# Gated recurrence levels: right-half queries only, two heads to a PSUM bank, one masked copy for both

### What is the reference?

```python
def gla_chunk(S, q, k, v, g):
    cum = jnp.cumsum(g, axis=2)
    inter = jnp.einsum('bhtc,bhcv->bhtv', q * jnp.exp(cum), S)
    ...
    diff = cum[:, :, :, None, :] - cum[:, :, None, :, :]
    decay = jnp.where(causal, jnp.exp(jnp.where(causal, diff, 0.0)), 0.0)
    A = jnp.einsum('bhtc,bhsc,bhtsc->bhts', q, k, decay)
    intra = jnp.einsum('bhts,bhsv->bhtv', A, v)
    ...
    return S_new, inter + intra
```

### What does the change do?

At the seven levels only the right-half columns (64 of 128) of each chunk are streamed against the chunk's 128 columns as weights. The results of heads 0 and 1 lie side by side in bank 1, those of heads 2 and 3 in bank 2, and one masked copy of 512 elements serves two heads, writing only the right-half columns of `pairT`. The counts on the semaphores follow. The diagonal stays as it was.

```diff
             def level(lv, heads):
                 if lv < GLA_LEVELS:
                     pe.wait_ge(g_l, lv + 1)
+                    half, pair = P >> (lv + 1), heads[0] // 2
+                    if lv:
+                        pe.wait_ge(g_c, 2 * lv + pair - 1)
+                    for h in heads:
+                        for c in range(TT):
+                            keys = lev[lv % 2][:, h, c * P:(c + 1) * P]
+                            late = keys.rearrange("p (b t) -> p b t", t=2 * half)[:, :, half:2 * half]
+                            x = (h % 2 * TT + c) * P // 2
+                            mm = pe.matmul(psA[:, 1 + pair, x:x + P // 2], keys, late, start=True, stop=True)
+                    mm.then_inc(g_a, 1)
+                    return
                 for h in heads:
-                    if HEADS * lv + h >= 2:
-                        pe.wait_ge(g_c, HEADS * lv + h - 1)
+                    pe.wait_ge(g_c, 2 * GLA_LEVELS + h - 1)
                     for c in range(TT):
-                        if lv < GLA_LEVELS:
-                            left = right = lev[lv % 2][:, h, c * P:(c + 1) * P]
-                        else:
-                            left, right = kk[:, h, c * P:(c + 1) * P], q_rec[:, h, c * P:(c + 1) * P]
-                        mm = pe.matmul(psA[:, 1 + h % 2, c * P:(c + 1) * P], left, right, start=True, stop=True)
+                        mm = pe.matmul(psA[:, 1 + h % 2, c * P:(c + 1) * P], kk[:, h, c * P:(c + 1) * P],
+                                       q_rec[:, h, c * P:(c + 1) * P], start=True, stop=True)
                     mm.then_inc(g_a, 1)
...
             def pairs_of(lv, heads):
+                if lv < GLA_LEVELS:
+                    half, pair = P >> (lv + 1), heads[0] // 2
+                    late = lgm[:, lv, :].bitcast(U32).rearrange("p (b t) -> p b t", t=2 * half)[:, :, half:2 * half]
+                    dve.wait_ge(g_a, 2 * lv + pair + 1)
+                    if lv:
+                        dve.wait_ge(g_c, 2 * lv + pair - 1)
+                    dst = pairT[:, 2 * pair:2 * pair + 2, :].rearrange("p h (c b t) -> p (h c) b t", c=TT, t=2 * half)
+                    dve.copy_predicated(dst[:, :, :, half:2 * half],
+                                        late.unsqueeze(1).to_broadcast([P, 2 * TT, P // (2 * half), half]),
+                                        psA[:, 1 + pair, :].rearrange("p (x b t) -> p x b t", x=2 * TT, t=half)).then_inc(g_c, 1)
+                    return
                 mask = lgm[:, lv, :].bitcast(U32).unsqueeze(1).to_broadcast([P, TT, P])
                 for h in heads:
-                    dve.wait_ge(g_a, HEADS * lv + h + 1)
-                    if lv:
-                        dve.wait_ge(g_c, HEADS * (lv - 1) + h + 1)
+                    dve.wait_ge(g_a, 2 * GLA_LEVELS + h + 1)
+                    dve.wait_ge(g_c, 2 * GLA_LEVELS - 1 + h // 2)
```

More of the change, by code:

```diff
@@ L1111, in _ @@
                     level(lv, (2, 3))
-            pe.wait_ge(g_c, HEADS * (GLA_LEVELS + 1))
+            pe.wait_ge(g_c, 2 * GLA_LEVELS + HEADS)
             pe.wait_ge(g_q, 1)
@@ L1600, in _ @@
                     act.activation(el[:, :, 0:TT], cum[:, :, P - 1:T:P], ACT.Exp).then_inc(g_x, 1)
-                    act.wait_ge(g_c, HEADS * GLA_LEVELS)
+                    act.wait_ge(g_c, 2 * GLA_LEVELS)
                     act.activation(qd, cum[:, :, 0:T], ACT.Exp).then_inc(g_x, 1)
```

### What does the profiler show before the change?

The page is one execution under the profiler, slowest core; times in us unless marked ns, Lnnn a source line. Parts: engine busy times, 40 slices in busy tenths (PEclk is TensorE's granted clock), DMA queues, the critical chain, the costliest instruction groups (busy, mean ns, idle before and its releaser), DMA issues.

```text
span 3665.2 us, 45092 instructions
## 1 busy us (share of the span) xinstructions
PE 3520.7 (96%) x16850; PEld 2855.8 (78%) x16850; DVE 2137.4 (58%) x3166; ACT 1159.4 (32%) x1560; POOL 756.4 (21%) x302
## 2 busy tenths in 40 slices
PE   8999799998999998999999989999999999998998
PEld 7776578877788887888888868878888777777886
DVE  3354647979788875454455576654444534444573
ACT  3232333333444441211112233233332334433322
POOL 3201244540000003444444500010000242122000
PEclk9987899999999999999999999999999999999999
DMA  3100123443545556445544422222222221112222
GB/s 122 58 12 35 40 92 117 145 146 122 200 163 199 177 167 227 183 183 195 204 196 183 161 74 94 96 87 96 97 97 92 89 86 52 35 67 82 94 91 92
DMA packets 143217, 435.30 MB, mean 119 GB/s; under 512 B 11376, under 2 KB 44400, under 8 KB 134768
## 3 DMA queue, kind: packets, MB, share of 16 engines
q1 hardware_dynamic: 143088, 433.50, 34.0%
HBM read 364.25 MB, written 69.21 MB: 118 GB/s over the span
## 4 chain that ended last, share of the span: by engine, by line
issue 42%; PE 41%; POOL 11%; DVE 3%; ACT 1%; DMA 1%; POOLq 0%; SPq 0%; DVEq 0%; ACTq 0%
PE ring_banks L261 12%; PE ring_banks L262 12%; PE ring_banks L263 12%; POOL vlo L809 6%; POOL wlo L796 5%; PE ring_banks L1096 1%; PE ring_banks L1383 1%; PE work_banks L1352 1%; PE work_banks L1355 1%; DMA slot<-w 1%; PE work_banks L1059 0%; PE work_banks L1370 0%; DVE xx L1928 0%; DVE xn L1934 0%; PE work_banks L1062 0%
## 5 line engine op out<-in xcount | busy, mean ns | idle before, releaser
L261 PE MATMUL ring_banks<-xx,wlo 128*128 128x512 f32 x2768 | 1100.1, 397 | 25.8 <-DVE wlo L1877 9.5
L263 PE MATMUL ring_banks<-xx,whi 128*128 128x512 f32 x2768 | 1086.3, 392 | 0.0
L262 PE MATMUL ring_banks<-xx,whi 128*128 128x512 f32 x2320 | 910.2, 392 | 0.0
L1439 ACT ACTIVATE whi<-slot 128x1024 fp32r<-128x1024 f32 x427 | 451.3, 1059 | 1037.4 <-DMA slot<-w 601.7
L796 POOL TENSOR_TENSOR wlo<-slot,whi 128x1024 fp32r<-128x1024 f32 x166 | 421.0, 2542 | 1609.3 <-ACT whi L1439 1609.1
L261 PEld LDWEIGHTS ring_banks<-xx,wlo 128*128 128x128 f32 x2768 | 525.7, 190 | 141.3 <-DVE xx L1928 13.8
L263 PEld LDWEIGHTS ring_banks<-xx,whi 128*128 128x128 f32 x2768 | 524.6, 190 | 111.9
L809 POOL TENSOR_TENSOR vlo<-v,vhi 128x1024 fp32r<-128x1024 f32 x128 | 324.1, 2563 | 955.6 <-ACT vhi L1702 955.6
L262 PEld LDWEIGHTS ring_banks<-xx,whi 128*128 128x128 f32 x2320 | 440.6, 190 | 89.4 <-issue 0.5
L1877 DVE TENSOR_TENSOR wlo<-slot,whi 128x1024 fp32r<-128x1024 f32 x261 | 318.2, 1223 | 175.9 <-ACT whi L1439 165.5
L1702 ACT ACTIVATE vhi<-v 128x1024 fp32r<-128x1024 f32 x128 | 125.0, 1048 | 556.2 <-DMA v<-v 556.2
(11 more groups left out here) (426 smaller groups left out, 4917.3 us busy)
## 6 DMA issues: line engine op xcount, KB each, us to landing
slot<-w SPq DMA_DIRECT2D x301, 512.0 KB, 3.4
slot<-u SPq DMA_DIRECT2D x128, 512.0 KB, 4.0
v<-v SPq DMA_DIRECT2D x32, 2048.0 KB, 11.6
early<-early SPq DMA_DIRECT2D x128, 256.0 KB, 4.0
gates<-stage SPq DMA_DIRECT2D x16, 2048.0 KB, 13.1
gbuf<-gates SPq DMA_DIRECT2D x32, 1024.0 KB, 4.8
ge<-early SPq DMA_DIRECT2D x32, 1024.0 KB, 7.3
hT<-xT SPq DMA_DIRECT2D x8, 256.0 KB, 6.2
```

The source lines that it names most:

```text
L261: pe.matmul(out, w[1], x[0], start=start, stop=False)
L262: pe.matmul(out, w[0], x[1], start=False, stop=False)
L263: return pe.matmul(out, w[0], x[0], start=False, stop=stop)
L1439: act.activation(whi[s % RING], slot[s % RING], ACT.Copy).then_inc(whr, 1)
```

### How fast was the old version?

| | before |
|---|---|
| time, median of 3 runs | 3659.56 us |
| lowest and highest run | 3650.95 and 3666.73 us |
| profiled execution, its own time | 3667.0 us |
| its span | 3665.2 us |
| mean granted TensorE clock | 0.971 of full speed |
| TensorE matmul busy, whole span | 3520.7 us (96%) |
| VectorE busy, whole span | 2137.4 us (58%) |
| L1096, matmuls of the levels (lev) | 224 records, first at 216.1 us, last at 317.6 us |
| L2133, masked copies | 32 operations, 218.3 to 334.4 us, median 728 ns |

### Did it help?

Run time went up by 0.54%.

| | before | after |
|---|---|---|
| time, median of 6 runs | 3656.6 us | 3678.73 us |
| lowest and highest run | 3650.95 and 3666.73 us | 3668.12 and 3681.01 us |
| ratio, after to before | | 1.0054 (1.0036 to 1.0073) |
| span of the profiled execution | 3665.2 us | 3664.8 us |
| first level matmul to the end of the last diagonal one | 118.25 us | 130.49 us |

The account below looks back on a forecast made before the run. TensorE was taken to bound the stretch of the levels, busy 97.1 of 103.2 us. About 3.4 us from matmuls and 1 to 2 us from copies, taken as 4 off 3659.6, gave 3656 us, range 3646 to 3668 us.

Parts of the forecast that it names:

- the division of the saving by a clock of 0.79: Stretch of the levels: 2.7 us saved on matmuls becomes about 3.4 us at the mean granted clock of 0.79.
- the strongest way to the other side: Levels: sparser TensorE gets the lower clock more often, eight record runs take 3.75 us, 14 us more; slower had chance 0.05.
- The saving of the matmuls: Level matmuls on TensorE: 64 columns save likelier 0.012 us a record, at most 0.019, so 2.7 us for 224 records.
- The idea that the streamed columns are hidden: Level matmuls: columns alone do not set the cost, as each record also loads 128 weight columns; at most 0.019 us saved.
- VectorE's part: Levels: VectorE loses 14 copies of 0.73 us, 10 us in all, but nearly all of that is slack.
- a copy that leaves the chain in three steps: Three levels in steps without filler: a copy holding up the next matmuls goes, at most 3 x 0.64, about 1 to 2 us.
- the 3.4 us for the matmuls: Level matmuls on TensorE: the saving for 224 records at a clock of 0.79, with 5.3 us as the bound.
- That the stretch reaches the end: Behind the levels the chain runs on through TensorE, so the gain reaches the kernel's end: 3659.6 less 4 us.

Follow-up runs that it names:

- the second trace of the change: The changed kernel run once more with nothing altered, traced again; measured 3678.56 us, ratio 1.0045 to the kernel before.

### Why was the prediction wrong?

It forecast 3656 us, about 4 us faster, in a range of 3646 to 3668 us; the kernel came out at 3678.73 us against 3656.6 us, slower by 0.54% (0.36 to 0.73%).

**The main cause.** Halving the columns of the level matmuls makes the chip grant TensorE its lower clock level for longer. In the stretch of the levels, from the first level matmul to the last diagonal one, the mean granted clock went from 0.77 to 0.70 and the stretch from 118.25 to 130.49 us; stretch times clock stayed at 91 us. Putting the columns back alone, as waste and with everything else of the change in place, brought 111.13 us at a clock of 0.82 and the kernel to 3655.1 us. Halving the columns alone, with banks, copies and waits as before, gave 130.34 us at 0.70 and 3678.1 us. It isn't a matter of single traces: over the whole program the ten runs with the columns put back had a granted clock of 0.972 to 0.978, the 15 with halved columns on the same chip 0.967 to 0.970. Halving the columns also halves what these matmuls write to PSUM; no run parts the two.

**The step that failed** is the division of the saving by a clock of 0.79: the prediction took the clock of the kernel before as given, while the clock was what the change moved. The trace of before held a warning, if an unclear one. Where a filler (a projection tile of 24 records with 512 columns each) ran, the clock was 1.00, and where a step had none it was 0.57; but that second window also held 3.1 us of idle time, so that it did not tell a thin stream from a wait.

The prediction did name the fall of the clock as the strongest way to the other side, priced it at 14 us, some 3673 us, and gave it 5% of the chances, as though it were a rare accident, though the change thinned out the stream of every level. The way was the right one; that its price came near the measured 20 us was luck. It had eight runs of 16 level records fall from full clock to half. In the traces two of these eight fell, and from each record's start to the next one's the level records took 35.3 us before and 37.4 us after, 2.1 us more. The price left out what lies between them, which made up most of the loss: the attention matmuls went from 43.3 to 47.2 us (two score records 1.70 us instead of 0.94 us), and the fillers from 24.6 to 31.4 us, since they start at half clock (in one of them 0.43 us a record at first and 0.23 us later).

That the clock follows what TensorE was just doing agrees with the Trainium skill, "TensorE: Matmul & The Clock Gate", section "Part 1: The HAM clock gate (the "warmup" mystery)", which says that a monitor gates the clock by how busy the array has recently been. The trace agrees in that records at half speed stand behind a wait of 3.68 us. Idle gaps, which the examples of that section of the Trainium skill blame, do not explain the change, and here the measurement decides: by the records TensorE was busy for all of the 8 us in windows that stayed at 0.50, and it idled for 9.0 us of the stretch against 9.8 us before.

**The saving of the matmuls, 2.7 us at full clock, was mis-sized; it is some 0.7 us.** The prediction took 0.119 us from one 128-column record to the next and, from eight records of 16 columns in 0.96 us, 0.100 us (its sum gives 0.099) as the least that narrower ones could take. Both are means over a run whose first step differs from the others. The timeline shows it when it is cut behind the first two records of a run, with 16 and 128 columns in the kernel before, and with 64 after:

```profile
123.16 0.29 PE L1013 MATMUL work_banks<-raw,const 128*128 128x16 f32 x2
...
315.96 0.49 PE L1096 MATMUL ring_banks<-lev 128*128 128x128 f32 x2
...
272.08 0.43 PE L1096 MATMUL ring_banks<-lev 128*128 128x64 f32 x2
```

The other records of these runs follow at (0.96 - 0.29) / 6, (2.05 - 0.49) / 14 and (2.00 - 0.43) / 14, that is at 0.112, 0.111 and 0.112 us: the same with 16, 128 and 64 columns. So the rows of before had no saving per record to offer. What the halved columns saved is in the first step of a run, some 0.05 us at full clock in each of 14 runs (2.00 instead of 2.05 us), 0.7 us in all. The idea that the streamed columns are hidden held, and more strictly than was thought.

Each of these records has a weight load of 128 columns, which the change left in place. That this load sets the 0.112 us fits the Trainium skill, "TensorE: Matmul & The Clock Gate", section "Part 2: What happens when you issue a matmul", which says that the next tile's weights load while a matmul runs and that the load's time goes by its columns. No run here changed the columns of the weights, so that the load as the floor was argued and not shown; shown is that the streamed columns do not set it.

**VectorE's part was judged rightly as small.** Fourteen copies of 0.73 us went, 10 us in all, and VectorE's busy time in the stretch fell from 71.6 to 63.5 us, 8.1 us, since the last four shared copies take some 1.3 us each. Its wait for these matmuls, all masked copies taken together, grew from 27.7 to 49.6 us: slack, as forecast. The 1 to 2 us expected from a copy that leaves the chain in three steps was too much: in the trace of before such a copy held up TensorE once, and there the wait went from 3.14 to 2.46 us. (With the 3.4 us for the matmuls these terms add up to 4.4 to 5.4 us, of which the forecast took 4.)

With full columns the change is faster than before by 0.2% (0.06 to 0.33%), 7 us. Its stretch has the same 91 us in full-speed time, so that this gain, too, shows as clock. In the traces it lies behind that one wait: the clock stayed at half for 17.1 us there before, and for 3.4 us with full columns. Whether the shorter wait causes it, or the traced run of before merely had a lower clock than its typical run, was not tried.

**That the stretch reaches the end** held: outside it, the changed kernel and the one with full columns had 3545.7 and 3545.0 us on the same chip.

### What carries over to other kernels?

Before cutting the columns of small matmuls, compare the spacing of their records, without the first of a run, with that of narrower ones that load as many weights: where it is the same, the cut columns were free, and all that the cut did here was to thin out TensorE's stream. In a stretch where the granted clock swings between its two levels, price a change by the clock first, with all that runs between the changed matmuls; span times granted clock, stretch by stretch, tells work from clock in one multiplication, as far as the clock's decimals reach. Where the spans of two traces agree though the medians differ, compare the stretch that was changed, and trace the slower kernel again.

### What did the runs show of the hardware that was not expected?

- The clock followed not only waits but how much was streamed: with 517 records and 9.0 us of idle time in both, the stretch was granted 0.70 with 64 columns in each level matmul and 0.82 with 128 in nearly all of them.
- Half a matmul's columns cost no time when added as waste, and the kernel was 23 us faster for them: 3655.1 us with them, 3678.6 us without.
- Behind the first of a run, full-precision records with 128 columns of weights followed one another at 0.11 us at full clock with 16, 64 and 128 streamed columns alike.
- The masked copy of 512 elements became slow where the right halves are one or two elements long. The timeline of VectorE in the second trace of the change, last copy of the level with halves of four and first copies of the next level:

```profile
297.79 0.73 DVE L2142 COPY_PREDICATED raw<-levels,ring_banks 128x512 f32<-128x512 uint32 x1 [1.73 <-PE ring_banks L1096]
307.36 1.29 DVE L2142 COPY_PREDICATED raw<-levels,ring_banks 128x512 f32<-128x512 uint32 x1 [7.48 <-PE ring_banks L1096]
318.56 1.30 DVE L2142 COPY_PREDICATED raw<-levels,ring_banks 128x512 f32<-128x512 uint32 x1 [1.96 <-PE ring_banks L1096]
```

At the last two levels one shared copy takes some 1.3 us, nearly as long as the two copies of 0.73 us that it replaced. It costs next to nothing here: VectorE had waited 7.48 and 1.96 us for the matmuls before it, and only the last such copy holds up TensorE, whose second run of diagonal matmuls waits some 0.5 us for it.
